# First norm of a two-block transformer kernel: its modulation in two halves of the channels, with other orders of the first transfers and of the chunk turn

### Which function is being tuned?

```python
D_MODEL, SEQ, CTX_LEN, DEPTH, ADA_CHUNKS = 1024, 256, 256, 2, 6

def rmsnorm(x, g):
    xf = x.astype(jnp.float32)
    y = xf * lax.rsqrt(jnp.mean(xf * xf, axis=-1, keepdims=True) + EPS)
    return (y * g.astype(jnp.float32)).astype(x.dtype)

def modulate(h, shift, scale):
    return h * (1 + scale) + shift

def first_block(x, c, ctx, c_ctx, ada_w, ada_b, norm1_g, ...):
    for l in range(DEPTH):
        mod_l = (jax.nn.silu(c) @ ada_w[l] + ada_b[l]).reshape(b, ADA_CHUNKS, 1, D_MODEL)
        mod_c = (jax.nn.silu(c_ctx) @ ada_w[l] + ada_b[l]).reshape(ADA_CHUNKS, D_MODEL)
        h_l = modulate(rmsnorm(x, norm1_g[l]), mod_l[:, 0], mod_l[:, 1])
        h_c = modulate(rmsnorm(xc, norm1_g[l]), mod_c[0], mod_c[1])
        if l % 2 == 0:    # z = h @ w_in, width 2464, then attention and retention
            o_c, o_l = mla_retention_mixer(h_c, h_l, w_in[e], ...)
        else:             # a state-space scan over tokens, groups of 16 channels
            o_c, o_l = s5_mixer(h_c, h_l, p_f, p_b, s5_d[o], s5_w_glu[o], need_ctx)
        ...               # gated residual, second norm, MLP
```

### What does the change do?

- The conditions c and c_ctx and the identity are loaded on the SyncE queue ahead of the weights; the other constants go to GpSimd's queue, and the rows of x and the context follow there once ring tile 1 (the second) has landed, each row tile with a semaphore of its own. Two tables are loaded later.
- ada_w tiles come in the order n = 0, 2, 1; those of n = 3 come behind the first tile of w_in.
- The rows are normed before VectorE drains the first products. The turned columns stay in PSUM (one bank for each k) and are modulated from there into `hT`, first k = 0 to 3, then k = 4 to 7; the plain copies are gone.
- Part 0 of the first slice of z starts when the first half is ready. Between its four row tiles TensorE does the products of n = 3, the two turns of n = 1 and 3, and the transposes of the second half. The two ring slots of n = 3 are counted as used at the end of part 0.
- In the chunk turn all 16 of SyncE's transfers stand ahead of the matrix tile of group 3, in place of 8 there, 4 ahead of tile 4 and 4 ahead of tile 5.

```diff
--- before.py
+++ after.py
@@ -303,35 +303,40 @@
     def scalar_start(self, A):
         A.engine.sem_inc(self.sem("scalar_released"), BANKS)
         A.seen["scalar_released"] = BANKS
...
+
+    def sync_start(self, S):
+        a, e = self.a, S.engine
+        e.dma_start(self.ident[:], a["identity"]).then_inc(self.sem("conditions_loaded"), 16)
+        for at, src in ((0, a["c"]), (8, a["c_ctx"].rearrange("(a d) -> a d", a=1))):
+            e.dma_start(self.raw[at:at + 8, 0, :], src.rearrange("a (k n) -> (a k) n", n=P))\
+                .then_inc(self.sem("conditions_loaded"), 16)
+
+    n_conditions = 3 * 16
+    n_constants = 6 * 16
+    n_tables = 7 * 16
+    n_lags = 2 * 16
+
+    def pool_start(self, Q):
+        a, e = self.a, Q.engine
+        at = 16
+        for name, k in (("norm1_g", 16), ("norm2_g", 16), ("s5_d", 8), ("mla_q_norm_g", 2), ("mla_kv_norm_g", 1)):
+            e.dma_start(self.raw[at:at + k, 0, :], a[name].rearrange("a (k n) -> (a k) n", n=P))\
                 .then_inc(self.sem("constants_loaded"), 16)
             at += k
         e.dma_start(self.raw[0:96, 1, :], a["ada_b"].rearrange("l (k n) -> (l k) n", n=P))\
             .then_inc(self.sem("constants_loaded"), 16)
-
-    n_constants = 9 * 16
-    n_tables = 9 * 16
-
-    def pool_start(self, Q):
-        a, e = self.a, Q.engine
+        e.wait_ge(self.sem("slot1_loaded"), 16)
         for t in range(TT):
             src = a["x"] if t < TL else a["ctx"]
             r = (t % TL) * P
-            e.dma_start(self.x[:, t, :], src[0, r:r + P, :]).then_inc(self.sem("x_loaded"), 16)
-        for dst, name in ((self.rope_mla, "rope_mla"), (self.rope_ret, "rope_ret"), (self.lag, "lag"),
-                          (self.dlen, "decay_lengths"), (self.lengths, "retention_lengths")):
+            e.dma_start(self.x[:, t, :], src[0, r:r + P, :]).then_inc(self.sem(f"x{t}_loaded"), 16)
+        for j, name in enumerate(("ret_lg_f", "ret_lg_b")):
+            e.dma_start(self.lgr[:, 0, j * H:(j + 1) * H], a[name].to_broadcast([P, H]))\
+                .then_inc(self.sem("tables_loaded"), 16)
+        for dst, name in ((self.dlen, "decay_lengths"), (self.rope_mla, "rope_mla"), (self.rope_ret, "rope_ret")):
             e.dma_start(dst[:], a[name]).then_inc(self.sem("tables_loaded"), 16)
         for j, name in enumerate(("mla_qn_g", "mla_kn_g")):
             e.dma_start(self.gains[:, j, :], a[name].to_broadcast([P, QK])).then_inc(self.sem("tables_loaded"), 16)
-        for j, name in enumerate(("ret_lg_f", "ret_lg_b")):
-            e.dma_start(self.lgr[:, 0, j * H:(j + 1) * H], a[name].to_broadcast([P, H]))\
-                .then_inc(self.sem("tables_loaded"), 16)
 
     def pool_lora_weights(self, Q):
 
@@ -340,25 +345,36 @@
             e.wait_ge(self.sem("hT_from_" + name), Q.due("hT_from_" + name))
         for dst, name in ((self.w_uq, "mla_w_uq"), (self.w_ukv, "mla_w_ukv")):
             e.dma_start(dst, self.a[name][0].rearrange("(k p) n -> p k n", p=P)).then_inc(self.sem("lora_weights"), 16)
+        for dst, name in ((self.lag, "lag"), (self.lengths, "retention_lengths")):
+            e.dma_start(dst[:], self.a[name]).then_inc(self.sem("lags_loaded"), 16)
+
+    def needs_lags(self, lane):
+        if "lags_loaded" not in lane.seen:
+            lane.engine.wait_ge(self.sem("lags_loaded"), lane.due("lags_loaded", self.n_lags))
+
+    def tensor_conditions(self, T):
+        T.engine.wait_ge(self.sem("conditions_loaded"), T.due("conditions_loaded", self.n_conditions))
+        T.engine.transpose(self.ps[:, 0, 0:16], self.raw[0:16, 0, :], self.ident[0:16, 0:16])\
+            .then_inc(self.sem("psum_for_vector"), 1)
+        T.hand([0], "vector")
 
     def tensor_vectors(self, T):
+        for b in range(2):
+            T.engine.wait_ge(*T.freed(b))
         T.engine.wait_ge(self.sem("constants_loaded"), T.due("constants_loaded", self.n_constants))
-        ins = T.engine.transpose(self.ps[:, 0, 0:59], self.raw[0:59, 0, :], self.ident[0:59, 0:59])
+        T.engine.transpose(self.ps[:, 0, 0:59], self.raw[0:59, 0, :], self.ident[0:59, 0:59])
         ins = T.engine.transpose(self.ps[:, 1, 0:96], self.raw[0:96, 1, :], self.ident[0:96, 0:96])
         ins.then_inc(self.sem("psum_for_vector"), 1)
         T.hand([0, 1], "vector")
 
-    def vector_vectors(self, V):
+    def vector_conditions(self, V):
...
+        V.engine.tensor_copy(self.sm[:, 0:16], self.ps[:, 0, 0:16]).then_inc(self.sem("vector_released"), 1)
...
@@ -369,11 +385,21 @@
                                AX.X, ALU.add).then_inc(self.sem("vector_step"), 1)
         V.engine.wait_ge(self.sem("vector_step"), V.due("vector_step"))
 
-    def scalar_vectors(self, A):
...
+    def scalar_conditions(self, A):
+        A.engine.wait_ge(self.sem("conditions_loaded"), A.due("conditions_loaded", self.n_conditions))
+        self.scalar_table(A, ACT.Silu)
         A.engine.wait_ge(self.sem("c_ready"), A.due("c_ready"))
         A.engine.activation(self.cs[:, :, 0:2], self.sm[:, 0:16].rearrange("p (c k) -> p k c", k=KT),
                                    ACT.Silu).then_inc(self.sem("silu_c_ready"), 1)
         A.engine.wait_ge(self.sem("silu_c_ready"), A.due("silu_c_ready"))
+        self.scalar_table(A, ACT.Sqrt)
 
     def load_rows_of_columns(self, w, width):
 
@@ -385,11 +411,11 @@
 
         self.load_rows_of_columns(self.a["ada_w"][l, :, n * 512:(n + 1) * 512], 512)
 
-    def tensor_ada_products(self, T, bank):
+    def tensor_ada_products(self, T, bank, beside=False):
 
         T.engine.wait_ge(*T.freed(bank))
         for u in range(2):
-            slot = self.tile_begins(T)
+            slot = self.tile_opens(T) if beside else self.tile_begins(T)
             w = self.ring[:, slot, :].rearrange("p (k n) -> p k n", n=256)
             for k in range(KT):
                 q = 32 * (k % 4)
@@ -398,12 +424,12 @@
         ins.then_inc(self.sem("psum_for_vector"), 1)
         T.hand([bank], "vector")
 
-    def tensor_ada_turn(self, T, n, bank, rows_bank):
+    def tensor_ada_turn(self, T, n, bank, rows_bank, buffer=None):
 
         T.engine.wait_ge(*T.freed(rows_bank))
         T.engine.wait_ge(*T.freed(bank))
         for j in range(4):
-            ins = T.engine.matmul(self.ps[:, bank, 2 * j:2 * j + 2], self.ada_rows[:, n % 2, j * P:(j + 1) * P],
+            ins = T.engine.matmul(self.ps[:, bank, 2 * j:2 * j + 2], self.ada_rows[:, n % 2 if buffer is None else buffer, j * P:(j + 1) * P],
                                   self.sel[:, :], start=True, stop=True)
         ins.then_inc(self.sem("psum_for_vector"), 1)
         T.hand([bank], "vector")
@@ -432,61 +458,108 @@
         V.engine.tensor_copy(self.sm[:, 0:1], self.ident[:, 0:1]).then_inc(self.sem("modulation_ready"), 1)
         V.engine.wait_ge(self.sem("modulation_ready"), V.due("modulation_ready"))
 
+
+
+    OPEN_UNITS = ((0, 4, 6, 0), (2, 5, 7, 1), (1, 4, 6, 0), (3, 5, 7, 1))
+
     def tensor_open(self, T):
 
         self.tensor_ada_products(T, 4)
         self.tensor_ada_products(T, 5)
+        self.tensor_vectors(T)
+        for n, rows, bank, buffer in self.OPEN_UNITS[:2]:
+            self.tensor_ada_turn(T, n, bank, rows, buffer)
+        self.tensor_ada_products(T, 4)
         T.engine.wait_ge(self.sem("rows_ready"), T.due("rows_ready", TT))
-        for k in range(KT):
-            T.engine.wait_ge(*T.freed(k % 4))
+        self.tensor_turn_half(T, 0)
+
+    def tensor_turn_half(self, T, half):
+        for k in range(4 * half, 4 * half + 4):
+            T.engine.wait_ge(*T.freed(k))
             for t in range(TT):
-                ins = T.engine.transpose(self.ps[:, k % 4, t * P:(t + 1) * P], self.xnr[:, t, k * P:(k + 1) * P],
+                ins = T.engine.transpose(self.ps[:, k, t * P:(t + 1) * P], self.xnr[:, t, k * P:(k + 1) * P],
                                          self.ident[:, :])
             ins.then_inc(self.sem("psum_for_" + self.by_parity(k)), 1)
-            T.hand([k % 4], self.by_parity(k))
-        self.tensor_ada_turn(T, 0, 6, 4)
-        self.tensor_ada_turn(T, 1, 7, 5)
-        self.tensor_ada_products(T, 4)
-        self.tensor_ada_products(T, 5)
-        self.tensor_ada_turn(T, 2, 6, 4)
-        self.tensor_ada_turn(T, 3, 7, 5)
+            T.hand([k], self.by_parity(k))
+
+    def tensor_between(self, T, t):
+
+        if t == 0:
+            self.tensor_ada_products(T, 5, beside=True)
+        if t < 2:
+            n, rows, bank, buffer = self.OPEN_UNITS[2 + t]
+            self.tensor_ada_turn(T, n, bank, rows, buffer)
+        if t == 2:
+            self.tensor_turn_half(T, 1)
 
     def vector_open(self, V):
-        self.vector_ada_rows(V, 0, 4)
-        self.vector_ada_rows(V, 1, 5)
-        for k in range(0, KT, 2):
-            self.drain_plain(V, k)
-        self.vector_ada_bias(V, 0, 0, 6)
-        self.vector_ada_bias(V, 0, 1, 7)
-        self.vector_ada_rows(V, 2, 4)
-        self.vector_ada_rows(V, 3, 5)
-        self.vector_ada_bias(V, 0, 2, 6)
```

(143 more changed lines are left out.)

### What did one profiled run look like?

One profiled execution on the slowest core, in us unless ns is written; L12 is line 12 of the kernel. 1 busy time (PEld: TensorE's weight loads), 2 busy tenths in 40 slices (PEclk: granted clock), 3 DMA queues, 4 the chain that ended last, 5 costly groups with the idle time before them and its releaser, 6 DMA issues.

```text
span 2691.3 us, 26699 instructions
## 1 busy us (share of the span) xinstructions
PE 2447.2 (91%) x11065; PEld 1541.6 (57%) x11065; DVE 760.4 (28%) x1529; ACT 361.7 (13%) x779; POOL 204.0 (8%) x390
## 2 busy tenths in 40 slices
PE   5999889989999963689999999889999999889998
PEld 3445554434444432368548855558856874566873
DVE  2135562365474028222010003250002001242002
ACT  2122331100001023210000000230001000131000
POOL 1000000303545020000000000000000000000000
PEclk8999999999999986899999999899999999989999
DMA  7446512314444234435445444325444444514543
GB/s 253 156 141 221 187 57 68 91 63 141 153 141 145 79 108 174 165 117 157 144 161 174 147 153 134 105 78 161 148 151 152 156 148 133 154 47 141 157 148 102
DMA packets 277886, 370.97 MB, mean 138 GB/s; under 512 B 24571, under 2 KB 215638, under 8 KB 273030
## 3 DMA queue, kind: packets, MB, share of 16 engines
q1 hardware_dynamic: 260064, 332.22, 38.1%
q0 software_dynamic: 16560, 36.37, 4.3%
q10 hardware_dynamic: 1142, 0.67, 0.1%
HBM read 345.10 MB, written 22.02 MB: 136 GB/s over the span
## 4 chain that ended last, share of the span: by engine, by line
PE 85%; DVE 9%; DMA 2%; ACT 2%; issue 1%; SPq 0%; POOL 0%; DVEq 0%; ACTq 0%; POOLq 0%
PE banks L205 76%; DMA weights<-in_ada_w 1%; PE banks L1162 1%; PE banks L1191 1%; PE banks L2697 1%; PE banks L1180 1%; PE banks L2724 0%; DVE statistics L1205 0%; DMA weights<-in_w_in 0%; PE banks L1852 0%; PE banks L406 0%; DVE normed_rows L1454 0%; DVE row_vectors L1215 0%; PE banks L559 0%; DMA normed_rows<-h_columns 0%
## 5 line engine op out<-in xcount | busy, mean ns | idle before, releaser
L205 PE MATMUL banks<-h_columns,weights 128*128 128x256 f32 (+1 forms) x3840 | 948.0, 409 | 9.0 <-DVEq L2222 4.9
L205 PEld LDWEIGHTS banks<-h_columns,weights 128*128 128x128 f32 x3840 | 731.9, 191 | 212.1 <-issue 118.8
L205 PE MATMUL banks<-weights,big 128*128 128x512 f32 (+2 forms) x1984 | 710.2, 538 | 75.9 <-ACT big L865 53.1
L205 PEld LDWEIGHTS banks<-weights,big 128*128 128x128 f32 (+2 forms) x1984 | 314.9, 187 | 451.2 <-issue 370.4
L205 PE MATMUL banks<-weights,h_columns 128*128 128x512 f32 (+4 forms) x960 | 381.3, 556 | 24.4 <-issue 11.7
L205 PEld LDWEIGHTS banks<-weights,h_columns 128*128 128x128 f32 x960 | 186.9, 198 | 202.0 <-issue 152.6
L2273 DVE TENSOR_TENSOR big<-normed_rows,banks 128x256 f32<-128x256 f32 x88 | 37.1, 421 | 559.2 <-PE banks L205 559.2
L1918 POOL DMA_DIRECT2D s_inside<-kernel_lags x256 | 127.8, 508 | 46.8 <-ACT statistics L1902 44.4
L2287 POOL DMA_DIRECT2D row_vectors<-in_ln_g x6 | 3.3, 554 | 1439.1 <-DVE statistics L2329 873.4
L2259 ACT ACTIVATE normed_rows<-banks 128x256 f32<-128x256 f32 x88 | 33.8, 384 | 547.8 <-PE banks L205 547.8
L2299 DVE SCALAR_TENSOR_TENSOR x_rows<-banks,x_rows 128x512 f32<-128x512 f32 x24 | 16.6, 692 | 317.0 <-PE banks L205 317.0
(11 more groups left out here) (420 smaller groups left out, 1665.2 us busy)
## 6 DMA issues: line engine op xcount, KB each, us to landing
weights<-in_mlp_w SPq DMA_DIRECT2D x64, 1024.0 KB, 5.3
weights<-in_ada_w SPq DMA_DIRECT2D x48, 1024.0 KB, 7.3
weights<-in_ffn_w_gate SPq DMA_DIRECT2D x44, 1024.0 KB, 5.3
weights<-in_ffn_w_up SPq DMA_DIRECT2D x44, 1024.0 KB, 5.3
weights<-in_ffn_w_down SPq DMA_DIRECT2D x32, 1024.0 KB, 5.0
weights<-in_w_out SPq DMA_DIRECT2D x12, 1024.0 KB, 5.0
weights<-in_ffn_w_down SPq DMA_DIRECT2D x16, 768.0 KB, 4.4
weights<-in_w_in SPq DMA_DIRECT2D x16, 768.0 KB, 4.4
```

The source lines that it names most:

```text
L205: ins = T.engine.matmul(out, lhsT, rhs, start=start, stop=stop)
```

### How long did it take before?

| what | value |
| --- | --- |
| time, median of 3 | 2691.69 us (2687.27 to 2694.28) |
| profiled execution | 2693.12 us, its span 2691.3 us |
| TensorE busy | 2447.2 us, 91% of the span |
| VectorE, ScalarE, GpSimd busy | 28%, 13%, 8% |
| mean granted TensorE clock | 0.96 |
| chain that ended last, by engine | PE 85%, DVE 9%, DMA 2%, ACT 2% |

### Did it help?

About level: a run takes 0.24% less time than it did.

| | before | after |
| --- | --- | --- |
| time, median | 2690.05 us (2684.48 to 2694.89) | 2682.94 us (2679.26 to 2687.12) |
| ratio | | 0.9976, 95% interval 0.9968 to 0.9983 |
| profiled execution, its span | 2691.3 us | 2680.9 us |
| TensorE busy in the span | 2447.2 us | 2444.1 us |
| mean granted TensorE clock | 0.960 | 0.962 |

The kernel is 7.1 us faster. The forecast was 11.7 us under the median then known (2680 against 2691.69), with 2672 to 2689 as range. The two profiled executions lie 10.4 us apart; single executions of one kernel spread over 5 to 15 us, so the two spans exaggerate the difference, and the reading goes stage by stage. By the ratio the change is 0.24%, inside the band of 0.3% to which the prediction gave a chance of 0.22; its 0.74 stood on a larger gain.

A forecast was written before the change was run, and what follows sets the result against it. It took TensorE's wait for weight tiles in the opening and for SyncE's pieces in the chunk turn as bounds. The opening's 38 + 28 + 7.2 + 0.3 gave 73.5 instead of 81.0, 7.5 us; the turn 4 more: 2680 us, range 2672 to 2689.

The forecast's parts named there:

- the chunk turn: Turn's fourth group, starting at 1009.93: with all SyncE pieces issued first it starts near 1005.5, 4 us more gained.
- the earlier start of the matrix: Opening: part 0 of the first matrix can start 13 us earlier than 51.17, near 38.
- The end of the opening: First matrix slice on TensorE ends at 73.5 instead of 81.0 us, a gain of 7.5 us.
- the start of part 0: Opening: part 0 can start near 38, after the first half's transposes near 36 and its modulation.
- the work beside the matrix in the first slice: Part 0 also holds last products (2 x 1.3), other transposes (2.6), small turns (2 us): 7.2, plus 0.3 for waits and low clock.
- the rows' norm: Opening: the rows, loaded behind two tiles, land near 24, so their norm ends near 30.
- the loads: Ahead of the matrix: six modulation tiles, the rows and one matrix tile, about 30 us of transfers at 299 GB/s.
- The strongest way to the other side: Opening: late rows and the last modulation pair's wait eat the head start, lower clock costs a few us; time 2694 us.

### Why was the prediction right about the time, and wrong about the chunk turn?

**The main cause of the measured 7.1 us is the way the first norm is modulated, not the earlier start of the matrix.** The kernel before copied all turned columns and modulated them in place only when the last scale was there: 8.7 us passed between the last products and the first matrix, TensorE idled for 5.2 us of them at a stretch, and the matrix began at a granted clock of 0.50, so that its first slice took 29.9 us. Put back into the new kernel without its split, the in-place way moved the end of that slice from 74.2 to 79.5 us and the median from 2686.7 to 2692.2 us, which is the time of the kernel before (ratio 1.0006, 0.9998 to 1.0015). Half of those 5.3 us are the shorter way to the matrix (2.5) and half the clock (2.8: 64 records in 27.7 us at 1.00 instead of 30.5). In the kernel before, the clock fell already near 42 us, behind a wait of 3.05 us for a weight tile and ahead of the wait for the modulation, so which of the two waits brought its matrix to the lower level isn't shown. By the medians the way to modulate is worth 5.5 us and the split of the matrix 3.8, and the other orders of loads and transfers, taken alone, cost 2.3, which is within the noise; together that is 7.0 us.

**The end of the opening was forecast closely.** The prediction put the start of part 0 near 38 and the end of the first slice at 73.5 us instead of 81.0, a gain of 7.5; they came at 39.7 and 73.0, a gain of 8.0. The sum held since it counted all of TensorE's work behind the start and took the matrix at full clock, by the later slice's 32 records in 14.00 us. That it came out within 0.5 us is in part luck, since two errors cancelled: the start came 1.7 us late, and the work beside the matrix in the first slice took 5.6 us instead of 7.5. The start was late although the rows' norm ended at 28.1 and not near 30. The two turns and the products ahead of the transposes took 3.6 us each, where 16 records of such turns took 1.8 us in the kernel before and 32 records of such products 1.9 us later in the new kernel; the prediction has no term for that. What the prediction didn't say is that the full clock in the matrix was itself a gain: 2.2 of the 8.0 us are the 29.9 us slice of before at 27.7. It called the loads, six tiles and the rows instead of eight and two tiles, what sets the start. The traces say less for them: with all new orders of transfers but in-place modulation the slice ended at 79.5, only 1.5 us ahead of before, and the median showed no gain.

**What the split of the matrix gives is not settled.** The matrix starts at 39.7 instead of 46.5 us, but 5.6 us of the other work now stand inside it. Without the split the slice ended 1.2 us later in the trace, but the median was 2686.7 instead of 2682.9 us; the traced execution was 4.9 us shorter than that median. A start 11.5 us earlier is not a gain of 11.5; the end of the slice is what counts.

**The late rows cost nothing and bring nothing.** Issued at once, the rows made the weight tiles late, the third tile's products started 10 us later, and the first slice still ended at 72.8 us.

**The step that failed is the chunk turn, 4 of the forecast 11.5 us.** I took the last SyncE transfers, issued until 1002.7 between weight tiles, as what the fourth group waited for, and held that issuing them first would leave GpSimd's last issue as the bound, with 3.5 us to land. The landing time is the term that was wrong: in the kernel before, GpSimd's last piece already took 8.0 us to land, and it landed only 0.4 us ahead of SyncE's. In the new kernel SyncE's were all issued first, but GpSimd's last piece, of 32 KB, took 9.1 us to land where the median of its queue was 3.2 us, and the fourth group started 17.5 us after the first, against 16.9 before. With the old order back in the changed kernel the distance was 16.4 and the time 2682.06 us, the same. The bound is not the place in one queue but the DMA engines, which the 64 pieces share with 1 MB matrix tiles: with the loads of three tiles left out, the last piece took 3.1 us to land and the distance fell to 11.4 us. The fourth group's own tile is one of the three, but with the tiles loaded it had landed 5.3 us before the group started, so that group did not wait for it. The new order let two tiles go out from 988.2 us on, ahead of GpSimd's last pieces. The Trainium skill, page "DMA: Bandwidth & Descriptors", section "Queues, rings and completion order", says that each DMA engine takes turns between the queues that have work for it, packet by packet; by that rule a piece in GpSimd's queue is not ahead of a tile in SyncE's, and the traces agree (the last piece took 9.1 us beside tiles that were issued before it, and 3.1 us without them).

**The strongest way to the other side came only in a small part.** I had feared that the late rows, the wait for the last modulation pair inside the matrix and a lower clock would eat the head start. The trace shows TensorE without a gap from 39.7 us on: the last pair was there when the first row tile was done, at 43.3 us, and the clock stayed at 1.00. What came is about 3.5 us in front of the matrix, in which the turns and products above took twice their time; that this was the lower clock is argued from their durations, as the trace has no record of the clock before 36.3 us.

What stays open: 8.0 us in the opening and nothing in the turn make 8, the medians say 7.1 and the profiled spans 10.4, within the spread of single executions. With the rows at once and the new turn the median was 2688.2 us, 5 us over the same kernel with the old turn, and no trace shows why; that the new order of the turn costs some executions time isn't excluded. The kernel without the split, which has the new order too, likewise ran 4.9 us over its traced execution in the median.

### What carries over to other kernels?

Before work is moved ahead, ask how long the engine that follows idles in front of it and at which granted clock it then starts: here a wait of 4.9 us in front of a long matrix, cut to 1.9 by modulating out of PSUM and putting transposes that had to be done anyway behind the last products, gave 2.5 us of start and 2.8 us of matrix time, more than the new order of the loads. When a wait on a small transfer is to be shortened by issuing it earlier, look at what else the DMA engines move in the same stretch, and at how long the pieces of the other queues take to land in the trace of before: here the engines were busy for 0.85 to 0.98 of it, and the order only changed which piece came last. And compare ends of stages, not starts.

### What did the runs show of the hardware?

- In the kernel before, TensorE's granted clock was 0.99 in the 6 us up to 42, in which it was busy for 2.95, and 0.50 in the 12 us behind. In the new kernel without its split and with the in-place modulation put back it was 1.00 until 44 and 0.50 from 45 to 54, and TensorE idled from 44.2 to 49.0: the clock fell as that gap began, not at its end. With 1.9 us of idle time in front of the same matrix it stayed at 1.00. The Trainium skill, page "TensorE: Matmul & The Clock Gate", part "The HAM clock gate", says that the clock has just two levels, set by how busy TensorE has been. The traces agree on the two levels (0.50 and 1.00) and on the fall in the kernel before, just behind a wait of 3.05 us; what the one at 44 us answered to they don't show.
- In the chunk turn of the new kernel a 32 KB transfer of GpSimd's queue took 3.2 us to land in the median and 9.1 us at its longest, beside 1 MB tiles issued on another queue 3 to 4 us earlier. With those tiles left out the last one took 3.1 us.
